# Query rows kept over four input chunks that rest in DRAM, a place of their own for the probabilities, decode's Exp first in its slot, and earlier W_o casts

### What does this kernel compute?

```python
xp, xs = rms_norm(hp, attn_norm[i]), rms_norm(hs, attn_norm[i])
qp, kp, vp = project_qkv(xp, w_qkv[i], q_norm[i], k_norm[i])       # the same for xs
k_all = concatenate([gather_past(cache_k[i], page_table), ks_], axis=1)     # v_all likewise
lf_p = log_sigmoid(xp @ w_fgate[j] + b_fgate[j])                   # lf_s likewise
c_p = cumsum(lf_p, axis=1)
c_s = cumsum(concatenate([gather_past(cache_logf[j], page_table), lf_s], axis=1), axis=1)
# attention: softmax(q.k / sqrt(128) + c[t] - c[s], causal) @ v
mix_p = fox_attention(qp, kp, vp, c_p, c_p, 0, FOX_Q_BLOCK)
mix_s = fox_attention(qs, k_all, v_all, c_s[:, past_len:], c_s, past_len, qs.shape[1])
hp = hp + mix_p @ w_o[i];  hs = hs + mix_s @ w_o[i]
hp = hp + sq_relu_mlp(hp, mlp_norm[i], w_up[i], w_down[i])         # hs likewise
```

### What was edited?

- `q_rows`, decode's query rows for the 32-row score products, moves from the operand region onto the last four chunks of `xT`. Those chunks are stored to DRAM (`x_keep`) once all of `xT` is made and loaded back after the last decode scores; the W_o additions to those chunks wait for that.
- The loads of `q_rows` are issued ahead of the waits for the first page numbers and the first turned chunk, and so ahead of the key pages.
- `probs` moves into the place that `q_rows` leaves, so that it no longer lies over the high parts of the weight units; the casts of the first two W_o units no longer wait for the prompt's turned probabilities and stand earlier in the program.
- Decode's Exp stands ahead of the prompt's Exp in its slot on ScalarE.
- The first three pages of the first sequence are turned in slot 3 instead of slots 1 and 2.

```diff
+    KEPT = 4
-    PAGE_SLOT = [1 + n * 13 // 16 for n in range(NB * NPG)]
+    PAGE_SLOT = [max(3, 1 + n * 13 // 16) for n in range(NB * NPG)]
...
-        xT, _, _ = at("xT", [P, KC, T], F32)
+        xT, xT_at, xT_end = at("xT", [P, KC, T], F32)
...
-        q_rows, _, o = at("q_rows", [P, DB, NB, NKV, RQ], F32, o)
+        probs, _, o = at("probs", [P, NPS - 1, SEQ], F32, o)
...
+        q_rows, _, o = at("q_rows", [P, DB, NB, NKV, RQ], F32, xT_at + 4 * (KC - KEPT) * T)
+        assert o <= xT_end
...
-        probs, _, o = at("probs", [P, NPS - 1, SEQ], F32, w_hi_at)
-        assert o <= w_lo_at
...
+        x_keep = nc.dram_tensor("x_keep", [P, KEPT, T], F32).ap()
...
# SyncE
+            sp.wait_ge(xT_made, KC)
+            sp.dma_start(x_keep, xT[:, KC - KEPT:KC, :]).then_inc(x_kept, 16)
             sp.wait_ge(c_scaled, 1)
...
             load_c_dec(1)
+            sp.wait_ge(x_kept, X_KEPT)
+            sp.wait_ge(q_stored, Q_STORED)
+            for j in range(DB):
+                sp.dma_start(q_rows[:, j].rearrange("p b g r -> p (b g r)"),
+                             q_store[j * R:(j + 1) * R, :].unsqueeze(0).to_broadcast([P // R, R, NB * NH * DS])
+                             ).then_inc(q_loaded, 16)
...
             sp.wait_ge(kv_turned, 1)
-            sp.wait_ge(q_stored, Q_STORED)
-            for j in range(DB):
-                sp.dma_start(q_rows[:, j].rearrange("p b g r -> p (b g r)"),
-                             q_store[j * R:(j + 1) * R, :].unsqueeze(0).to_broadcast([P // R, R, NB * NH * DS])
-                             ).then_inc(q_loaded, 16)
...
                             load_unit((U_O + k) // 4, (U_O + k) % 4, cols(w_o_v, k, 0))
+                        sp.dma_start(xT[:, KC - KEPT:KC, :], x_keep).then_inc(x_back, 16)
...
# ScalarE, slot u
                     take_pT(u - TURN_LAG)
+                for b in seq_at(u, 2):
+                    s_exps(b)
                 if u < NU:
                     exps(u)
...
-                for b in seq_at(u, 2):
-                    s_exps(b)
...
+                for k in range(2):
+                    if u == LATE + 2 + 2 * k:
+                        split((U_O + k) // 4, (U_O + k) % 4)
                 for c in range(NH):
                     if MIXED_SLOT[c] == u:
                         mixed_hi(c)
-                if u == LATE + VALUE_LAG - 2:
-                    act.wait_ge(p_turned, LATE)
-                    split(U_O // 4, U_O % 4)
-                if u == LATE + VALUE_LAG:
-                    act.wait_ge(p_turned, LATE)
-                    split((U_O + 1) // 4, (U_O + 1) % 4)
...
# VectorE, slot u
+                if u == LATE + 2:
+                    split(U_O // 4, U_O % 4)
                 for c in range(NH):
                     if MIXED_SLOT[c] == u:
                         mixed_lo(c)
-                if u == LATE + VALUE_LAG - 2:
-                    split(U_O // 4, U_O % 4)
...
+                if m >= KC - KEPT:
+                    dve.wait_ge(x_back, X_BACK)
                 nc.vector.tensor_tensor(halves(xT[:, m, :]), halves(xT[:, m, :]), o_acc(m), ALU.add
```

More of the change, by code:

```diff
@@ L341, in fox_layer @@
         q_stored, Q_STORED = pages_loaded, 16 + 16
+        x_kept, X_KEPT = x_loaded[0], 32 + 16
+        x_back, X_BACK = x_loaded[1], 32 + 16
         q_loaded, Q_LOADED = gain_loaded, 64 + 16 * DB
```

### What did one profiled run look like?

The page is one execution under the profiler, slowest core; times in us unless marked ns, Lnnn a source line. Parts: engine busy times, 40 slices in busy tenths (PEclk is TensorE's granted clock), DMA queues, the critical chain, the costliest instruction groups (busy, mean ns, idle before and its releaser), DMA issues.

```text
span 2140.2 us, 44585 instructions
## 1 busy us (share of the span) xinstructions
PE 2073.2 (97%) x17411; PEld 2016.2 (94%) x17411; DVE 1584.3 (74%) x2505; ACT 1016.5 (47%) x1927; POOL 307.5 (14%) x491
## 2 busy tenths in 40 slices
PE   8999997888999989999999999999999999999999
PEld 7999995666999989999999999998999999999999
DVE  6766654554433598888888888899888888888876
ACT  6333323445423455555555555565545555555554
POOL 2410002444111231111111111110000000000000
PEclk9999998999999999999999999999999999999999
DMA  6323325774332236464645454585555555455554
GB/s 167 96 82 93 89 75 189 248 246 150 85 87 83 67 101 170 121 167 123 167 119 169 130 157 137 151 261 170 143 144 139 143 138 146 140 148 142 167 165 110
DMA packets 437180, 300.98 MB, mean 141 GB/s; under 512 B 17618, under 2 KB 407476, under 8 KB 437028
## 3 DMA queue, kind: packets, MB, share of 16 engines
q1 hardware_dynamic: 423812, 266.46, 44.4%
q0 software_dynamic: 13168, 32.53, 4.6%
q10 hardware_dynamic: 48, 0.02, 0.0%
HBM read 260.20 MB, written 38.73 MB: 140 GB/s over the span
## 4 chain that ended last, share of the span: by engine, by line
PE 83%; DVE 6%; DMA 4%; issue 3%; ACT 2%; SPq 2%; POOL 0%; DVEq 0%; ACTq 0%
PE ps L2421 10%; PE ps L2424 10%; PE ps L2423 10%; PE ps L2483 8%; PE ps L2485 8%; PE ps L2484 8%; PE ps L2089 7%; PE ps L2090 7%; PE ps L2093 7%; DMA d_raw<-u_rows 3%; PE ps L2318 1%; DVE w_lo L1903 1%; PE ps L2269 1%; PE ps L2296 1%; DVE s_sum L1927 1%
## 5 line engine op out<-in xcount | busy, mean ns | idle before, releaser
L2483 PE MATMUL ps<-d_fac,w_hi 128*128 128x272 f32 x1792 | 523.4, 292 | 11.4 <-DVE w_lo L1903 6.3
L2485 PE MATMUL ps<-d_fac,w_lo 128*128 128x272 f32 x1792 | 518.1, 289 | 0.0
L2484 PE MATMUL ps<-d_fac,w_hi 128*128 128x272 f32 x1792 | 516.4, 288 | 0.0
L2089 PE MATMUL ps<-act_lo,w_hi 128*128 128x272 f32 x1280 | 349.8, 291 | 3.9 <-DVE w_lo L1394 2.9
L2483 PEld LDWEIGHTS ps<-d_fac,w_hi 128*128 128x128 f32 x1792 | 337.2, 188 | 17.0 <-issue 13.8
L2090 PE MATMUL ps<-act_hi,w_hi 128*128 128x272 f32 x1280 | 346.3, 289 | 0.0
L2484 PEld LDWEIGHTS ps<-d_fac,w_hi 128*128 128x128 f32 x1792 | 337.6, 188 | 0.0
L2485 PEld LDWEIGHTS ps<-d_fac,w_lo 128*128 128x128 f32 x1792 | 337.1, 188 | 0.0
L2093 PE MATMUL ps<-act_hi,w_lo 128*128 128x272 f32 x1280 | 265.8, 289 | 0.0
L2089 PEld LDWEIGHTS ps<-act_lo,w_hi 128*128 128x128 f32 x1280 | 241.8, 189 | 7.3 <-issue 5.9
L2090 PEld LDWEIGHTS ps<-act_hi,w_hi 128*128 128x128 f32 x1280 | 241.8, 189 | 0.0
(11 more groups left out here) (302 smaller groups left out, 4388.4 us busy)
## 6 DMA issues: line engine op xcount, KB each, us to landing
w_raw<-in_w_up SPq DMA_DIRECT2D x128, 512.0 KB, 6.4
w_raw<-in_w_down SPq DMA_DIRECT2D x100, 512.0 KB, 5.0
w_raw<-in_w_qkv SPq DMA_DIRECT2D x48, 512.0 KB, 3.8
u_rows<-t_buf POOLq DMA_DIRECT2D x128, 136.0 KB, 2.1
d_raw<-u_rows SPq DMA_DIRECT2D x31, 544.0 KB, 4.0
v_page<-in_cache_v SPq DMA_DIRECT2D x64, 256.0 KB, 5.0
w_raw<-in_w_o SPq DMA_DIRECT2D x32, 512.0 KB, 3.9
d_raw<-u_rows SPq DMA_DIRECT2D x31, 408.0 KB, 5.6
```

Of the source, the lines that this page charges most:

```text
L2089: pe.matmul(out[:, a, :], wh, l[:, cols], start=start, stop=False)
L2483: pe.matmul(out, wh[:, c % 4], lo, start=start and c == 0, stop=False, skip_group_check=not start)
L2484: pe.matmul(out, wh[:, c % 4], hi, start=False, stop=False, skip_group_check=not start)
L2485: ins = pe.matmul(out, wl[:, c % 4], hi, start=False, stop=c == UC - 1, skip_group_check=not start)
```

### What were the times without the change?

| | |
|---|---|
| time, median of 3 runs | 2141.95 us (2139.92 to 2144.92) |
| the profiled execution | 2141.79 us, span 2140.2 us |
| TensorE busy | 2073.2 us (97%) |
| VectorE busy | 1584.3 us (74%) |
| ScalarE busy | 1016.5 us (47%) |
| GpSimd busy | 307.5 us (14%) |
| chain that ended last | TensorE 83%, VectorE 6%, DMA 4%, issue 3%, ScalarE 2% |
| HBM traffic | 260.20 MB read, 38.73 MB written |

### What happened to the run time?

The edit saved 0.68% of the run time.

| | before | after |
|---|---|---|
| time, median of 5 runs each | 2141.95 us (2135.73 to 2144.92) | 2126.38 us (2123.05 to 2130.13) |
| ratio to before, 95% interval | | 0.9932 [0.9909, 0.9955] |
| span of the profiled execution | 2140.2 us | 2124.8 us |

The account below looks back on a forecast made before the run. Attention leaves TensorE idle and the chain after it runs on TensorE, so savings there should reach the end: 8 us (decode's Exp), 3 (W_o cast) and 5 (start) sum to 16, 2142 to 2126 us, range 2115 to 2138.

Parts of the forecast that it names:

- The start's term: Attention's start, TensorE idle 10.6 us behind VectorE's first key page: wait nearly vanishes, gain about 5 us, four issues' cost.
- The later turning of the first pages: Attention's start: first page turned two slots later, named beside the moved query-row loads for the vanishing wait; no separate size.
- Decode's Exp: Mid-attention, ScalarE: put first in its slot it starts 1.2 to 1.9 us sooner; 1.1 us for seven sequences, 8 us.
- The W_o term: First W_o product: TensorE's 2.9 us wait for the first unit's split goes, as it lies two slots ahead; 3 us.
- The copy of the four chunks: Chunks copied out and back while transfers are idle or the chunks are not needed for long: costs nothing.
- The loss that the prediction gave as the other side: Later prompt Exp holds VectorE and score buffers, chunks' return delays last bias row: 8 us more, 2150 us; slower 0.05.

### Why was the prediction right in the sum and wrong in two of its terms?

The main cause is the transfer of decode's query rows, worth about 10 of the 15 us: it no longer goes ahead of the key pages. In the kernel before, the four loads were issued at 333.9 us, right ahead of the key pages on SyncE's queue; in the changed kernel they lie at 305 us, where little else is moved. SyncE's issues before:

```profile
333.88 2.36 SPq L591 DMA_DIRECT2D q_rows<-q_store  x4
336.45 3.65 SPq L576 DMA_DIRECT2D k_even<-in_cache_k  x4
```

After:

```profile
304.94 2.66 SPq L576 DMA_DIRECT2D q_rows<-q_store  x4
...
332.63 1.95 SPq L588 DMA_DIRECT2D k_even<-in_cache_k  x4
```

And the key pages' landing (issues, KB each, median us from issue to landing), before:

```profile
k_even<-in_cache_k SPq DMA_DIRECT2D x8, 256.0 KB, 12.9
```

After:

```profile
k_even<-in_cache_k SPq DMA_DIRECT2D x8, 256.0 KB, 4.8
```

At 305 us their 1 MB moved at 99 GB/s with 0.26 of the transfer engines busy and was done 13 us after the first issue. What this does ahead of the pages shows in the kernel before (busy time of the engines by window, then clock, transfer share and GB/s):

```profile
335.50:339.50 4.00, 3.13 (x26) 2.42 (x24) 2.26 (x8) 3.18 (x7) 0.00 (x0) 1.00 0.28 101
340.00:350.50 10.50, 2.02 (x11) 1.01 (x9) 0.02 (x1) 0.64 (x2) 0.00 (x0) 0.84 1.06 255
351.00:355.50 4.50, 0.87 (x3) 0.58 (x4) 4.24 (x13) 1.52 (x4) 2.13 (x4) 0.50 0.27 102
```

The first page was issued at 336.45 us, but the share stays at 0.28 until 339.5 us; then all engines are busy for 10 us, and behind that a quarter of them goes on alone. VectorE gets its first page at 350.7 us. This fits pages of which every engine carries a part, with a quarter of the engines still at work on the query rows when the others are free; which transfer an engine held when, and why the share stays low until 339.5 us, the traces do not show. The experiments settle the cause without it. With the loads alone put back in their place, the kernel took 2138.07 us, 0.9977 of the time before instead of 0.9932, so this place is worth about 9.6 us of the 15 (by the intervals 4 to 15). With the loads in that place but cut so that 32 partitions lead instead of 4 repeats, it took 2126.51 us, 0.9929: the whole gain, without the move. So it was neither SyncE's issuing nor the order as such, but a transfer that used a quarter of the engines. The Trainium skill, page "DMA: Bandwidth & Descriptors", section "Rules for kernel authors", says that an outermost dimension of fewer than 16, such as a leading broadcast of c copies, confines a transfer to at most c engines; this trace agrees, 4 repeats and a share of 0.26.

**The start's term was right in kind and too small.** The prediction argued that the page wait would nearly vanish (it did, 10.6 to 0.6 us on TensorE) but priced the gain at what four issues of SyncE cost, about 5 us. The step that failed is this price: it took the cost of issuing a load for the cost of the load. SyncE's issuing was itself slow because of that transfer: the first four pages took 3.65 us to issue before and 1.95 us after, and 1.97 us with the loads in their old place but cut the other way. The trace gives 8.4 us for the start, the times 9.6. That not all of the saved wait would be gained was right: the first sequence's scores came 12.3 us sooner, counted from the stage's start, and 4 us of that were lost again before the second's, where a wait of 3.8 us for value pages is new.

**The later turning of the first pages counted for little.** The prediction named it beside the move of the loads as what takes the page wait away. With the first three pages turned in slots 1 and 2 again the kernel took 2127.44 us, a ratio of 0.9947, whose interval [0.9928, 0.9966] holds 0.9932; with the loads in their old place and the later turning kept, VectorE still waited 9.6 us for the first page.

**Decode's Exp had the right mechanism and about the right size.** The prediction let decode's Exp start ahead of the prompt's, as its logits are done earlier. In the fifth sequence before, 2.0 us lay between the last piece of decode's logits (457.51 us) and its Exp (459.48 us). In the changed kernel, third sequence, the chain has 0.5 us (408.74 to 409.23 us), and the prompt's Exp comes behind:

```profile
408.70 0.04 DVE sprob L1626
...
409.23 0.57 ACT sprob L1047
...
410.47 0.61 ACT probs L1027 x2
```

The prediction said 8 us for seven sequences. The move alone in the old kernel measured 6.0 us (0.9972, interval 3.4 to 8.6 us), undone in the new one 7 us; the stretch between the second and the eighth sequence's scores shortened by 4.2 to 4.8 us, and TensorE's idle time in it by 2.3 to 5.0 us. TensorE's waits for this Exp fell by more, from 15.7 to 6.4 or 7.0 us, so part comes back elsewhere, as the prediction counted. One place where that shows is not the one it named, VectorE's reciprocal behind a later prompt Exp: in all six traces with decode's Exp first, TensorE waits 2.9 us in four waits for ScalarE's copy of the turned decode probabilities, and in the two with the old order it never does.

**The W_o term was wrong: 3 us predicted, nothing measured.** The prediction took TensorE's 2.9 us wait for the low weight part as the gain. It assumed that nothing else would end at the same time. Before, TensorE's first W_o product stood so:

```profile
533.98 0.36 PE L2089 MATMUL ps<-act_lo,w_hi 128*128 128x272 f32 x1 [2.86 <-DVE w_lo L1394]
```

The trace after shows what took the place of that wait:

```profile
513.13 1.06 ACT L933 CAST w_hi<-w_raw 128x1024 fp32r<-128x1024 f32 x1
...
514.22 1.23 DVE L1399 TENSOR_TENSOR w_lo<-w_raw,w_hi 128x1024 fp32r<-128x1024 f32 x1 [1.05 <-ACT w_hi L933]
...
515.50 0.68 DVE L1596 CUSTOM_DVE_ANT_0 probs_more<-ps,gate_even 128x512 f32<-128x512 f32 x1
...
516.22 0.72 ACT L1027 ACTIVATE probs_more<-probs_more,nmax 128x512 f32<-128x512 f32 x1 [1.54 <-DVE nmax L1596]
...
516.94 1.17 ACT L1058 CAST act_hi<-kq 128x544 fp32r<-128x544 f32 x2
...
517.60 1.62 DVE L1661 TENSOR_TENSOR act_lo<-kq,act_hi 128x544 fp32r<-128x544 f32 x2 [0.37 <-ACT act_hi L1058]
...
518.73 0.36 PE L2096 MATMUL ps<-act_lo,w_hi 128*128 128x272 f32 x1 [2.85 <-DVE act_lo L1661]
```

VectorE now makes the low weight part ahead of the prompt's logits. These come later, so ScalarE waits 1.54 us for them, and the cast of the first mixed chunk, which stands behind that Exp in ScalarE's order, comes later too. TensorE's first W_o product waits 2.85 us for the chunk where it waited 2.86 us for the weight. The same two engines do the same work ahead of the same product; only its order changed. With the casts put back alone the kernel took 2125.20 us and the ratio was 0.9931, that of the changed kernel (0.9932). Its interval, 0.9910 to 0.9952, would still hold a loss of 3 us; but TensorE's two kinds of waits there add up to 4.3 us, against 4.5 us with the earlier cast.

**The copy of the four chunks cost nothing that can be seen**, as predicted: attention is reached at 331.8 us with the copy out ahead of it and at 331.7 us in the run without it that moves decode's Exp alone; from the last score product to the MLP's first product it is 225.0 us against 224.9. The loss that the prediction gave as the other side, 8 us, did not come.

So the predicted 16 us were 5 + 8 + 3 (the start, decode's Exp, the W_o cast), and the measured 15 to 16 us are about 10 + 6 + 0, each part known to a few us. That the total came out to the microsecond is luck: a term too small by half met one that was 3 us too large and one that may have been 2 us too large.

### What carries over to other kernels?

Price a load that others queue behind by how long it occupies the transfer engines and how many of them it uses, not by its issue or its bytes alone: a low share at a steady rate where little else is moved (here 0.26 at 99 GB/s) was the sign of a lopsided transfer, and re-cutting it so that many partitions lead did here what moving it did. A wait that ends on one of two engines' results is not worth its length until you have followed the other result of the same engines: here, work moved ahead of what the other needs only renamed the wait.

### What did the runs show of the hardware that was not expected?

Cut so that all transfer engines share the work, the query rows still moved at 238 GB/s at a share of 1.00 (336 to 342 us, with the first pages already among them), where the pages behind them moved at 392 GB/s at a share of 1.05. On a quarter of the engines the same rows had moved at 99 GB/s, which is a quarter of 392; so the slower rate shows only with all engines on them. Both move pieces of 2 KB; the query rows read one 256 KB tensor four times. Whether that is the reason was not tried.
